# Token rows and expert results by way of a table in device memory, in a two-layer decoder trunk with eight experts

## The chip, the cores and the metric

The kernel runs on 1 core of one Trainium2 chip. The metric is the device time of one execution in microseconds (us), lower is better. A core has TensorE (PE, matrix products), VectorE (DVE), ScalarE (ACT), GpSimd (POOL) and SyncE (SP, which here only issues transfers); they run side by side and meet at semaphores. SBUF is the memory on the chip, PSUM the eight banks into which TensorE writes (`bank[0]` to `bank[7]`).

## What is computed

Two layers: a token mixer and a dense SwiGLU, then a second mixer and eight expert SwiGLUs of which each of the 256 tokens uses two. The part that matters here:

```
def moe_swiglu(h, router_w, exp_w_gate_up, exp_w_down):
    logits = (h @ router_w).astype(jnp.float32)
    top_v, top_i = lax.top_k(logits, TOP_K)              # TOP_K = 2
    gates = jax.nn.softmax(top_v, axis=-1)
    combine = jnp.sum(jax.nn.one_hot(top_i, N_EXPERTS, dtype=jnp.float32) * gates[..., None], axis=-2)
    y = jnp.zeros(h.shape, jnp.float32)
    for e in range(N_EXPERTS):                           # 8
        y = y + combine[..., e:e + 1] * swiglu(h, exp_w_gate_up[e], exp_w_down[e], D_FF_EXPERT)
    return y.astype(h.dtype)                             # h is 256 x 1024, D_FF_EXPERT = 3584
```

## The kernel before, in words

All weights pass once through a ring of six buffers of 128 x 2048 float32 (1024 KB each, a "unit"). SP loads unit n as soon as PE has used unit n - 6 (`load`, L298). ACT copies a landed unit in two halves to `weights_hi` (`split`, L894), DVE subtracts that from the raw unit in two halves to get `weights_lo` (L1268, the subtraction is L1272), and PE then multiplies three times per tile (`passes`, L428: hi by hi, hi by lo, lo by hi).

An expert takes up to 128 tokens at a time (a second round is there for experts with more; it does not run with these inputs). Its 3584 inner columns go in 7 steps of 512. One step (`middle_step`, L838) uses six units on PE: two units of gate columns into `bank[0]`, four transposes of the activations of the step before (`expert_turn`, L812) into `bank[2]`, two units of up columns into `bank[1]`, and two units of the down weights of the step before into `bank[3]` and `bank[4]`, which add up over the seven steps. ACT makes the silu of `bank[0]` (L1202), DVE the product with `bank[1]` (L1714), ACT and DVE the hi and lo parts of the turned activations (L1196 and L1718, `down_lo`).

At the change of experts, three more things stand on PE. Between the last `expert_turn` and the last down product it gathers the next expert's tokens by 16 products with a 0/1 matrix (`gather`, L826; the matrix `pick` is made by DVE, L1676). After the last down product it does the gate product of the next expert's first step. Then, once ACT and DVE have split the expert's result into `y_s` (L1243, L1724), it sends the result back to the tokens by eight products with the turned matrix (L882, L884) into four banks; ACT and DVE scale these by the gates (L1252, L1783) and POOL adds them to `x` (L420). The matrix is turned at the start of the expert (L863). The tokens of an expert stand in the first 128 columns of `hT`; its other 128 hold the turned activations.

## Time and profile before

| | |
|---|---|
| Median of 3 runs | 1476.41 us (1472.98 to 1477.3) |
| The profiled execution | 1473.47 us |
| Its span, first to last instruction | 1471.7 us |
| Granted TensorE clock, mean | 0.995 |
| PE busy | 1428.5 us (97%) |
| DVE busy / ACT busy / POOL busy | 1176.4 (80%) / 984.6 (67%) / 61.3 us (4%) |
| Read from device memory | 419.68 MB, 286 GB/s over the span |

Times in the profile are us from the span's start. The part up to 466 us is the two mixers, the dense feed-forward part (173 to 345 us of it) and the routing; the eight experts take the rest, and the last 12 us are the last expert's products with the turned matrix, the final norm and the output. A busy PE is not a PE at its peak, since the ends of matmuls are modelled; start times are better read than durations.

### The profile page before, as it was taken

The numbers are of one execution on the slowest core, as the hardware profiler recorded it, in microseconds if no ns is written. First come the engines' busy times: TensorE is split into PE (matmuls) and PEld (weight loads), VectorE is DVE, ScalarE is ACT, GpSimd is POOL, SyncE is SP. The second block draws the span as 40 slices with busy tenths as digits, with TensorE's granted clock in tenths as the row PEclk, the third lists the DMA queues.
The fourth block names the chain that finished last, engine by engine and source line by source line (L and its number), as shares of the span: only waits on it lengthen the run. The fifth ranks groups of instructions, "written<-read, shape, count | busy, mean of one in ns | idle before, by whom it ended". The sixth has DMA issues, their size and how long they took to land.

```text
span 1471.7 us, 21342 instructions
## 1 busy us (share of the span) xinstructions
PE 1428.5 (97%) x7345; PEld 1201.4 (82%) x7345; DVE 1176.4 (80%) x1280; ACT 984.6 (67%) x1241; POOL 61.3 (4%) x57
## 2 busy tenths in 40 slices
PE   6999999999998999999999999999999999999997
PEld 5886799998867888888888888888888888888885
DVE  5655644454667899999899899989989989998996
ACT  6455643344555777777777777777777777777774
POOL 2000000000000000200200020020010002001000
PEclk9999999999999999999999999999999999999999
DMA  8450455555413999899899999989989999998993
GB/s 291 159 187 29 144 173 196 173 191 160 164 44 115 373 376 374 310 376 375 315 368 372 337 347 373 375 316 369 374 320 365 376 332 352 375 371 319 365 375 142
DMA packets 190858, 421.11 MB, mean 286 GB/s; under 512 B 6656, under 2 KB 33360, under 8 KB 190832
## 3 DMA queue, kind: packets, MB, share of 16 engines
q1 hardware_dynamic: 190336, 419.55, 78.9%
q10 hardware_dynamic: 288, 1.05, 0.2%
q0 software_dynamic: 208, 0.16, 0.1%
q8 instruction: 17, 0.28, 0.1%
q14 instruction: 9, 0.07, 0.0%
HBM read 419.68 MB, written 1.05 MB: 286 GB/s over the span
## 4 chain that ended last, share of the span: by engine, by line
PE 82%; DVE 8%; issue 5%; ACT 2%; DMA 2%; DVEq 0%; SPq 0%; ACTq 0%
PE bank L430 25%; PE bank L432 25%; PE bank L431 25%; DVE weights_lo L1272 4%; PE bank L833 2%; PE bank L812 1%; DMA weights_raw<-in_exp_w_gate_up 1%; DMA weights_raw<-in_w_in_a 1%; ACT weights_hi L898 1%; ACT swa_scores L1147 0%; DVE expert_y L1783 0%; ACT mem_probs L970 0%; PE bank L450 0%; DVE hT_lo L1718 0%; DVE swa_scores L1569 0%
## 5 line engine op out<-in xcount | busy, mean ns | idle before, releaser
L1272 DVE TENSOR_TENSOR weights_lo<-weights_raw,weights_hi 128x1024 fp32r<-128x1024 f32 (+1 forms) x796 | 955.1, 1247 | 115.7 <-ACT weights_hi L898 112.4
L898 ACT ACTIVATE weights_hi<-weights_raw 128x1024 fp32r<-128x1024 f32 (+1 forms) x796 | 794.2, 1052 | 233.0 <-DMA weights_raw<-in_exp_w_gate_up 118.7
L430 PE MATMUL bank<-weights_hi,hT_hi 128*128 128x512 f32 (+2 forms) x1472 | 578.6, 393 | 11.3 <-DVE weights_lo L1272 5.4
L432 PE MATMUL bank<-weights_lo,hT_hi 128*128 128x512 f32 (+2 forms) x1472 | 571.8, 388 | 0.0
L431 PE MATMUL bank<-weights_hi,hT_lo 128*128 128x512 f32 (+2 forms) x1472 | 570.8, 388 | 0.0
L430 PEld LDWEIGHTS bank<-weights_hi,hT_hi 128*128 128x128 f32 x1472 | 277.2, 188 | 69.6 <-issue 7.9
L432 PEld LDWEIGHTS bank<-weights_lo,hT_hi 128*128 128x128 f32 x1472 | 277.0, 188 | 57.8
L431 PEld LDWEIGHTS bank<-weights_hi,hT_lo 128*128 128x128 f32 x1472 | 277.4, 188 | 54.6
L430 PE MATMUL bank<-hT_hi,weights_hi 128*128 128x256 f32 x384 | 109.2, 284 | 0.6 <-DVE hT_lo L1310 0.6
L432 PE MATMUL bank<-hT_lo,weights_hi 128*128 128x256 f32 x384 | 108.6, 283 | 0.0
L431 PE MATMUL bank<-hT_hi,weights_lo 128*128 128x256 f32 x384 | 108.6, 283 | 0.0
L420 POOL TENSOR_TENSOR x<-expert_y,x 128x512 f32<-128x512 f32 x28 | 52.6, 1899 | 1291.6 <-ACT expert_y L1252 1278.9
L430 PEld LDWEIGHTS bank<-hT_hi,weights_hi 128*128 128x128 f32 x384 | 73.6, 192 | 1.4 <-issue 0.8
L431 PEld LDWEIGHTS bank<-hT_hi,weights_lo 128*128 128x128 f32 x384 | 73.6, 192 | 0.6
L432 PEld LDWEIGHTS bank<-hT_lo,weights_hi 128*128 128x128 f32 x384 | 73.6, 192 | 0.0
L1718 DVE TENSOR_TENSOR hT_lo<-bank,hT_hi 128x512 fp32r<-128x512 f32 x56 | 38.3, 684 | 8.0 <-ACT hT_hi L1196 8.0
L1098 ACT ACTIVATE ffn_aT<-ffn_act 128x512 fp32r<-128x512 f32 x11 | 7.0, 632 | 54.3 <-DVE ffn_act L1483 54.3
L1196 ACT ACTIVATE hT_hi<-bank 128x512 fp32r<-128x512 f32 x56 | 32.5, 580 | 15.1 <-PE bank L812 15.1
L1714 DVE TENSOR_TENSOR expert_act<-expert_silu,bank 128x512 f32<-128x512 f32 x56 | 38.0, 679 | 0.0
L430 PE MATMUL bank<-weights_hi,mT_hi 128*128 128x512 f32 (+1 forms) x96 | 35.0, 365 | 0.5 <-DVE mT_lo L1370 0.5
L1483 DVE TENSOR_TENSOR ffn_act<-ffn_silu,bank 128x512 f32<-128x512 f32 x11 | 7.6, 688 | 34.5 <-PE bank L432 34.5
L432 PE MATMUL bank<-weights_lo,ffn_aT 128*128 128x512 f32 x88 | 34.7, 395 | 0.0
(268 smaller groups left out, 974.9 us busy)
## 6 DMA issues: line engine op xcount, KB each, us to landing
weights_raw<-in_exp_w_gate_up SPq DMA_DIRECT2D x224, 1024.0 KB, 5.1
weights_raw<-in_exp_w_down SPq DMA_DIRECT2D x112, 1024.0 KB, 4.8
weights_raw<-in_ffn_w_gate_up SPq DMA_DIRECT2D x22, 1024.0 KB, 5.0
weights_raw<-in_ffn_w_down SPq DMA_DIRECT2D x11, 1024.0 KB, 4.7
weights_raw<-in_w_in_a SPq DMA_DIRECT2D x9, 1024.0 KB, 6.6
weights_raw<-in_w_out SPq DMA_DIRECT2D x8, 1024.0 KB, 4.8
weights_raw<-in_w_in_b SPq DMA_DIRECT2D x6, 1024.0 KB, 5.0
weights_raw<-in_w_mem_kv SPq DMA_DIRECT2D x4, 1024.0 KB, 10.8
```

The lines of the kernel that those rows point to most:

```text
L420: pool.tensor_tensor(xo, y_scaled[i][:], xo, ALU.add).then_inc(x_added, 1)
L430: mm(psum, st[0], mv[0], start=first, stop=False)
L431: mm(psum, st[1], mv[0], start=False, stop=False)
L432: return mm(psum, st[0], mv[1], start=False, stop=last)
L812: ins = tr(bank[2][:, i * P:(i + 1) * P], e_act[:, i * P:(i + 1) * P], ident[:])
L833: ins = mm(bank[6 + k // 4][:, k % 4 * P:(k % 4 + 1) * P], xn[:, b, k * P:(k + 1) * P], pick[:, b, :], start=(b == 0), stop=(b == 1))
L898: A(whi[n % RING][:, half], raw[n % RING][:, half], ACT.Copy).then_inc(weights_hi, 1)
L1196: A(e_aT[0], bank[2][:].rearrange("p (a b) -> p a b", a=4), ACT.Copy).then_inc(e_hi, 1)
L1272: ins = V.tensor_tensor(wlo[n % RING][:, half], raw[n % RING][:, half], whi[n % RING][:, half].bitcast(F32), SUB)
L1483: V.tensor_tensor(f_act[par][:], f_silu[par][:], bank[5 + 2 * par][:], MUL).then_inc(f_act_ready, 1)
L1714: V.tensor_tensor(e_act[:], e_silu[:], bank[1][:], MUL).then_inc(e_act_ready, 1)
L1718: V.tensor_tensor(e_aT[1], bank[2][:].rearrange("p (a b) -> p a b", a=4), e_aT[0].bitcast(F32), SUB).then_inc(e_lo, 1)
```

## The change

A table `slots` in device memory has 128 rows of 1024 for each expert and round. POOL fills it with zeros during the dense part (16 transfers of 512 KB). After the routing DVE works out, for each token, the two rows of the table that it owns (`slot_ids`), and POOL writes each token's row to both by four indirect transfers of 128 rows. For experts 2 to 8 SP loads the expert's 128 rows as one 512 KB transfer (`tokens_of`), PE turns them by eight transposes (`turn_rows`), and ACT and DVE write their parts into the half of `hT` that the running expert does not use. The gate and up products of the next expert's first step are thereby part of an ordinary step, in which the down product is still the old expert's. The results of experts 1 to 7 are copied from `bank[3]` and `bank[4]` to `y_sb` by ACT and DVE, POOL writes them over the expert's rows of the table, and near the end POOL fetches each token's two rows by four indirect transfers; DVE scales and adds them to `x` in four steps of the last expert (`add`). The last expert still goes the old way, by products with the turned matrix. Within the expert loop DVE subtracts a unit whole (`split_whole`) instead of in halves.

```diff
@@ SP
+            def tokens_of(t):
+                sp.wait_ge(slots_written, 16 * 2 * TB)
+                sp.wait_ge(gathered, t * 2)
+                sp.dma_start(slot_rows[:], slots[bass.ds(t * P, P), :]).then_inc(rows_loaded, 16)
...
+                with sp.Fori(0, NE - 1) as e:
+                    base = sp.snap(e * E_UNITS + first)
+                    steps(1, 4, base, e)
+                    tokens_of(sp.snap(e + (r * NE + 1)))
+                    steps(4, E_STEPS, base, e)
+                    after = sp.snap(base + (E_UNITS - 2))
+                    gate_up(after, U_EXP + 4, sp.snap(e + 1), 0)
+                    down_rows(after + 4, U_EXP + 8, e, E_STEPS - 1)
@@ POOL
+            pool.wait_ge(weights_used, U_FFN)
+            for t in range(NE * ROUNDS):
+                pool.dma_start(slots[t * P:(t + 1) * P, :], zeros[:]).then_inc(zeros_written, 16)
...
+                    pool.indirect_dma_start(slots, at, xn[:, b, :], None).then_inc(slots_written, 16)
...
+            with pool.Fori(0, others) as t:
+                pool.wait_ge(e_y_act, t + 1)
+                pool.wait_ge(e_y_dve, t + 1)
+                pool.dma_start(slots[bass.ds(t * P, P), :], y_sb[:]).then_inc(y_written, 16)
+                pool.wait_ge(y_written, t * 16 + 16)
+                pool.sem_inc(y_free, 1)
...
+                    pool.indirect_dma_start(y_of[b][i][:], None, slots, at).then_inc(y_gathered, 16)
@@ PE
+            def turn_rows(t):
+                pe.wait_ge(rows_loaded, t * 16)
+                for k in range(KT):
+                    ins = tr(bank[6 + k // 4][:, k % 4 * P:(k % 4 + 1) * P], slot_rows[:, k * P:(k + 1) * P], ident[:])
+                    if k % 4 == 3:
+                        ins.then_inc(gathered, 1)
...
+            def step(s, par, first=False, last=False, rows_of=None, gathers=None, y_of_others=None):
+                m = s - 1
                 pe.wait_ge(e_silu_ready, s)
-                expert_gate_up(0, U_EXP + 4, m)
+                expert_gate_up(0, U_EXP + 4, m, par, gathers)
                 pe.wait_ge(e_act_ready, s)
                 expert_turn()
-                expert_gate_up(1, U_EXP + 4, m)
+                if rows_of is not None:
+                    turn_rows(rows_of)
+                expert_gate_up(1, U_EXP + 4, m, par)
                 pe.wait_ge(e_lo, s)
-                expert_down(U_EXP + 8, m, first_of is not None, False)
+                if y_of_others is not None:
+                    pe.wait_ge(e_y_act, y_of_others)
+                    pe.wait_ge(e_y_dve, y_of_others)
+                expert_down(U_EXP + 8, m, first, last)
...
+                step(pe.snap(steps + (E_STEPS - 1)), par, rows_of=None if last else t + 1)
+                if not last:
+                    step(pe.snap(steps + E_STEPS), 1 - par, last=True, gathers=t + 2)
+                    step(pe.snap(steps + (E_STEPS + 1)), 1 - par, first=True, y_of_others=t + 1)
+                    return
@@ DVE
+            def split_whole(n, m):
+                dve.wait_ge(weights_hi, m * 12 + (2 * n + 2))
+                V.tensor_tensor(wlo[n % RING][:], raw[n % RING][:], whi[n % RING][:].bitcast(F32),
+                                SUB).then_inc(weights_lo, 1)
+            def step(s, tokens=None, y_of=None, add=None, ahead=4):
+                m = s - 1
+                split_whole(U_EXP + 8, m)
+                split_whole(U_EXP + 9, m)
+                down_lo(s)
+                if y_of is not None:
+                    dve.wait_ge(y_free, y_of + 1)
+                    dve.wait_ge(weights_used, y_of * (6 * E_STEPS) + (U_EXP + E_UNITS + 4))
+                    V.tensor_copy(y_sb[:, 512:D], bank[4][:]).then_inc(e_y_dve, 1)
+                if tokens is not None:
+                    gathered_lo(*tokens)
+                split_whole(U_EXP + 10, m)
+                split_whole(U_EXP + 11, m)
+                activate(s + 1, U_EXP + 7, m)
+                if add is not None:
...
+                    V.scalar_tensor_tensor(x[:, b, :], y_of_tokens[b][i][:], route[:, 196 + 2 * i + b:197 + 2 * i + b],
+                                           x[:, b, :], MUL, ADD).then_inc(x_final, 1)
```

In the two listings below, `weights_hi_65` and the like are buffers of the ring, and a row with x8 stands for eight instructions. The first place is PE at the end of an expert. Before, the four transposes of the activations (L812) are followed by the gather of the next expert's tokens (L833), then by the last down product:

```order
L432 MATMUL bank<-weights_lo_60,hT_hi 128x512
L869 REGISTER_ALU
L812 MATMUL bank<-ident,expert_act 128x128 x4
L871 REGISTER_ALU
L871 COMPARE_AND_BRANCH
L828 REGISTER_ALU
L833 MATMUL bank<-pick,xn 128x128 x16
L871 UNCONDITIONAL_BRANCH
L436 REGISTER_ALU
L430 MATMUL bank<-weights_hi_61,hT_hi 128x512
```

In the changed kernel the same place, one step earlier in the expert, reads:

```order
L482 MATMUL bank<-weights_lo_56,hT_hi 128x512
L862 MATMUL bank<-ident,expert_act 128x128 x4
L889 ISA
L891 MATMUL bank<-ident,slot_rows 128x128 x8
L486 REGISTER_ALU
L480 MATMUL bank<-weights_hi_63,hT_hi 128x512
```

The 16 products (32 instructions in the trace) have given way to 8 transposes, and an up product of the running expert follows them.

The second place is DVE in the expert loop. Before, a unit is two instructions (the wait is on ACT's half each time):

```order
L1272 TENSOR_TENSOR weights_lo_59<-weights_raw_53,weights_hi_65 128x1024 [waits weights_hi]
L1271 REGISTER_ALU
L1272 TENSOR_TENSOR weights_lo_59<-weights_raw_53,weights_hi_65 128x1024 [waits weights_hi]
L1271 REGISTER_ALU
L1272 TENSOR_TENSOR weights_lo_60<-weights_raw_54,weights_hi_66 128x1024 [waits weights_hi]
```

In the changed kernel, in the step that hands back a result, `expert_aT_155` being the lo part of the turned activations:

```order
L1833 TENSOR_TENSOR weights_lo_59<-weights_raw_53,weights_hi_65 128x2048 [waits weights_hi]
L1832 REGISTER_ALU
L1833 TENSOR_TENSOR weights_lo_60<-weights_raw_54,weights_hi_66 128x2048 [waits weights_hi]
L1821 TENSOR_TENSOR expert_aT_155<-bank,expert_aT_154 128x512 [waits expert_aT_hi]
L1844 REGISTER_ALU
L1845 ISA [waits expert_y_free]
L1846 COPY expert_y<-bank 128x512 [waits weights_used]
```

One instruction now covers a whole unit and waits for both of ACT's halves; the copy of the result stands behind the lo part, ahead of the next units.

The third place is POOL's loop over the experts. Before it adds to `x`:

```order
L420 TENSOR_TENSOR x<-expert_y_144,x 128x512 [waits y_weighted_act]
L420 TENSOR_TENSOR x<-expert_y_145,x 128x512 [waits y_weighted_dve]
L418 REGISTER_ALU
L420 TENSOR_TENSOR x<-expert_y_146,x 128x512 [waits y_weighted_act]
L420 TENSOR_TENSOR x<-expert_y_147,x 128x512 [waits y_weighted_dve]
```

Now it issues transfers only, and the four fetches stand behind the loop:

```order
L463 ISA [waits expert_y_dve,expert_y_act]
L463 DMA slots<-expert_y 128x1024
L464 ISA
L460 ISA [waits y_written]
L460 COMPARE_AND_BRANCH
L470 DMA token_y_147<-slots,slot_ids 128x1024 [waits slots_written]
L470 DMA token_y_149<-slots,slot_ids 128x1024
L470 DMA token_y_148<-slots,slot_ids 128x1024
L470 DMA token_y_150<-slots,slot_ids 128x1024
```

The additions on POOL are gone; DVE makes them in the last expert.

## Rows read from the trace of the kernel before

**Rows 1.** The page: busy us, share of the span and instructions of each engine.
```profile
PE 1428.5 (97%) x7345; PEld 1201.4 (82%) x7345; DVE 1176.4 (80%) x1280; ACT 984.6 (67%) x1241; POOL 61.3 (4%) x57
```

**Rows 2.** The page: the chain that ended last, share of the span by engine.
```profile
PE 82%; DVE 8%; issue 5%; ACT 2%; DMA 2%; DVEq 0%; SPq 0%; ACTq 0%
```

**Rows 3.** Busy time in stretches: steps of one expert, a boundary, the dense part.
```profile
core 0: us, PE busy (x) PEld busy (x) DVE busy (x) ACT busy (x) POOL busy (x), PEclk, DMA share, GB/s
980.00:1080.00 100.00, 99.64 (x451) 82.10 (x450) 93.59 (x88) 77.00 (x84) 3.27 (x2) 1.00 1.01 370
1080.00:1104.00 24.00, 24.00 (x126) 20.42 (x125) 20.39 (x22) 16.81 (x22) 4.23 (x3) 1.00 0.80 292
173.00:345.00 172.00, 172.00 (x1232) 162.33 (x1230) 86.00 (x82) 69.39 (x80) 0.00 (x0) 1.00 0.54 183
```

**Rows 4.** PE's own waits, 466 to 1453 us: total us, times, longest.
```profile
PE bank L430 <- DVE hT_lo L1718: 2.5, 7, 0.4
PE bank L833 <- DVE pick L1676: 1.1, 1, 1.1
```

**Rows 5.** SP's waits, 957 to 1205 us: total us, times, longest.
```profile
SPq L304 <- PE bank L432: 189.7, 84, 6.0
```

**Rows 6.** The chain in order of time: two gathers (start us, us).
```profile
1081.00 3.57 PE bank L833 x32
...
1205.05 3.57 PE bank L833 x32
```

**Rows 7.** PE's timeline (start us, us) at a boundary, and two later steps.
```profile
1080.40 0.60 PE L812 MATMUL bank<-ident,expert_act 128*128 128x128 f32 x4
1080.83 3.74 PE L833 MATMUL bank<-pick,xn 128*128 128x128 f32 x32
1084.33 0.48 PE L430 MATMUL bank<-weights_hi,hT_hi 128*128 128x512 f32 x1
...
1095.35 0.40 PE L882 MATMUL bank<-mT_hi,pickT 128*128 128x512 f32 x1
...
1097.21 0.39 PE L430 MATMUL bank<-weights_hi,hT_hi 128*128 128x512 f32 x1
...
1142.64 0.60 PE L812 MATMUL bank<-ident,expert_act 128*128 128x128 f32 x4
...
1159.45 0.60 PE L812 MATMUL bank<-ident,expert_act 128*128 128x128 f32 x4
```

**Rows 8.** Timelines of ACT, DVE and PE in the step of 1159.45 us.
```profile
1159.13 2.01 ACT L898 ACTIVATE weights_hi<-weights_raw 128x1024 fp32r<-128x1024 f32 x2 [0.56 <-DMA weights_raw<-in_exp_w_down]
...
1160.22 2.36 DVE L1272 TENSOR_TENSOR weights_lo<-weights_raw,weights_hi 128x1024 fp32r<-128x1024 f32 x2 [0.21 <-ACT weights_hi L898]
1162.50 0.68 DVE L1718 TENSOR_TENSOR hT_lo<-bank,hT_hi 128x512 fp32r<-128x512 f32 x1
...
1165.38 0.39 PE L430 MATMUL bank<-weights_hi,hT_hi 128*128 128x512 f32 x1
```

**Rows 9.** Transfers by kind: count, KB each, median us from issue to landing.
```profile
weights_raw<-in_exp_w_down SPq DMA_DIRECT2D x112, 1024.0 KB, 4.8
...
weights_raw<-in_ffn_w_down SPq DMA_DIRECT2D x11, 1024.0 KB, 4.7
...
out_x<-out_sb SPq DMA_DIRECT2D x2, 512.0 KB, 2.6
...
router_raw<-in_router_w POOLq DMA_DIRECT2D x1, 32.0 KB, 6.7
```

**Rows 10.** Timelines of DVE and PE between the routing and the first expert.
```profile
462.93 1.28 DVE L1631 SCALAR_TENSOR_TENSOR xn<-x,stats,expert_gain 128x1024 f32<-128x1024 f32 x1
...
469.41 0.17 DVE L1689 RECIPROCAL route<-route 128x2 f32<-128x2 f32 x1
469.61 0.16 DVE L1690 TENSOR_TENSOR route<-route 128x2 f32<-128x2 f32 x1
...
471.36 0.69 DVE L1707 TENSOR_TENSOR hT_lo<-bank,hT_hi 128x512 fp32r<-128x512 f32 x1 [0.51 <-DVE route L1699]
...
472.11 0.50 PE L430 MATMUL bank<-weights_hi,hT_hi 128*128 128x512 f32 x1 [0.55 <-DVE hT_lo L1707]
```

More of the change, by code:

```diff
@@ L349, in _, with gate_up, down_rows, steps @@
-            load_experts(0)
+            def gate_up(n, slot_n, e, j):
+                for i, (c0, k0) in enumerate(((0, 0), (0, 4), (F_EXP, 0), (F_EXP, 4))):
+                    src = exp_w_gate_up[0, e, k0 * P:(k0 + 4) * P, bass.ds(j * E_STEP + c0, E_STEP)]
+                    load(n + i, slot_n + i, src.rearrange("(k p) c -> p k c", p=P))
+            def down_rows(n, slot_n, e, j):
+                for u in range(2):
+                    load(n + u, slot_n + u, down[e, j, u])
+            def steps(first, end, base, e):
+                with sp.Fori(first, end) as j:
+                    n = sp.snap(base + j * 6 - 2)
+                    gate_up(n, U_EXP + 4, e, j)
+                    down_rows(n + 4, U_EXP + 8, e, j - 1)
@@ L886, in _ @@
                         ins.then_inc(scattered, 1)
+            gather_first()
+            expert_gate_up(0, U_EXP, 0, 0, 1)
+            expert_gate_up(1, U_EXP, 0, 0)
+            pe.wait_ge(routed, 1)
+            rounds = pe.value_load(rounds_i[0:1, 0:1], min_val=1, max_val=ROUNDS)
+            pairs = pe.snap(rounds * (NE // 2) - 1)
+            step(1, 0, first=True)
+            with pe.Fori(0, pairs) as pair:
+                for par in range(2):
+                    expert(pe.snap(pair * 2 + par), par, False)
+            final = pe.value_load(rounds_i[0:1, 1:2], min_val=NE - 2, max_val=ROUNDS * NE - 2)
+            expert(final, 0, False)
+            expert(pe.snap(final + 1), 1, True)
         @block.scalar
@@ new lines, in _ @@
+            nc.scalar.preload_act_table(ACT.Silu)
+            gathered_hi(1, 0)
+            feed(2)
+            act.wait_ge(weights_used, U_EXP + 2)
+            A(e_silu[:], bank[0][:], ACT.Silu).then_inc(e_silu_ready, 1)
+            feed(2)
+            act.wait_ge(routed, 1)
+            rounds = act.value_load(rounds_i[0:1, 0:1], min_val=1, max_val=ROUNDS)
+            pairs = act.snap(rounds * (NE // 2) - 1)
+            step(1)
+            with act.Fori(0, pairs) as pair:
+                for par in range(2):
+                    expert(act.snap(pair * 2 + par), par, False)
@@ new lines, in _, with expert @@
+            y_of_tokens = y_of
+            def expert(t, par, last):
+                steps = dve.snap(t * E_STEPS)
+                if last:
+                    make_pick(t)
+                    for b in range(TB):
+                        ins = V.tensor_copy(gate_now[:, b:b + 1], route[:, bass.ds(t + (128 + 16 * b), 1)])
+                    then(ins)
+                    step(dve.snap(steps + 2))
+                    for j in range(3, E_STEPS):
+                        step(dve.snap(steps + j), add=j - 3, ahead=2 if j == E_STEPS - 1 else 4)
+                    down_lo(steps + E_STEPS)
+                    output_lo(0)
+                    output_lo(1)
+                    return
+                with dve.Fori(2, E_STEPS - 1) as j:
+                    step(dve.snap(steps + j))
+                step(dve.snap(steps + (E_STEPS - 1)), tokens=(t + 2, 1 - par))
+                step(dve.snap(steps + E_STEPS))
+                step(dve.snap(steps + (E_STEPS + 1)), y_of=t)
```

319 lines of the change are left out of this document (147 added, 172 removed).

## The prediction

> **What bounds the kernel now.** I read the page first: PE is busy for 97% of the span [rows 1] and carries 82% of the chain that ended last [rows 2]. That alone does not say that PE is the limit, since transfers are close behind, so I read the expert loop by stretches. Over 100 us of one expert's steps PE has no gap and the DMA engines show a share of 1.01 at 370 GB/s; in the 24 us around a change of experts PE is still full, but DMA falls to 0.80 and 292 GB/s [rows 3]. So the boundary is PE's own time, and the loads rest meanwhile. The waits agree: in nearly 1000 us PE waits 2.5 us for the turned activations and 1.1 us for the matrix [rows 4], while SP waits 189.7 of 248 us for PE to free a buffer [rows 5]. The work that sets the end is therefore the row of PE instructions, and what the change is worth is what it takes out of that row, less what it makes PE wait.
>
> **Size of a boundary.** From one gather to the next a whole expert takes 1205.05 - 1081.00 = 124.05 us [rows 6]. An undisturbed step takes 1159.45 - 1142.64 = 16.81 us [rows 7]; seven make 117.67. A boundary thus costs 6.38 us beyond its steps. Of this the gather is 1084.33 - 1080.83 = 3.50 us and the products that return the result 1097.21 - 1095.35 = 1.86 us [rows 7]; the other 1.02 us are the two transposes of the matrix, the changes between kinds of product and the short wait of [rows 4]. There are seven boundaries: 44.7 us.
>
> **What the change adds to PE.** Eight transposes per boundary. Four of the same shape take 1080.83 - 1080.40 = 0.43 us, the change of kind included [rows 7], so eight cost at most 0.86 and, from the gather's 32 instructions in 3.50 us, hardly over 0.88. I take 0.8; seven make 5.6 us. The gate and up products of the next expert's first step stay as many as they were. The last expert's way out is unchanged.
>
> **The start of the experts.** DVE now does about a dozen small operations on the routing ahead of its first token subtraction: two more before the round count, nine for the row numbers, two for the gates. One that waits for the one before starts 0.20 us after it (469.41 to 469.61); those that don't wait cost less. PE's first expert product waits for that subtraction, which itself waits for the end of the routing arithmetic [rows 10]. An estimate from these rows is 11 x 0.2 = 2.2 us, all on the path. Bounds: 1 us and 3.5 us.
>
> **What is hidden.** (a) The 16 zero writes, 8.4 MB, are issued when the dense part begins. The DMA share there is 0.54 at 183 GB/s [rows 3], and a unit lasts PE 1.05 MB / 183 GB/s = 5.7 us, so with six buffers it is 34 us from a load's issue to the buffer's release; less 4.7 to land [rows 9], 5.7 in use and some 10 for the splits, a unit stands ready for over 10 us. At the 370 GB/s of the steps the zeros are 23 us of DMA time. I take nothing; with no sharing at all the cost would be 23 - 10 = 13 us.
> (b) POOL's additions go, which no one on the path waited for.
> (c) DVE's whole-unit subtraction is at most the 2.36 us of two halves [rows 8], but starts after ACT's second half. In the step of [rows 8] ACT ends the second down unit at 1161.14; DVE ended it at 1162.58 and the lo part of the activations at 1163.18, and PE began the down product at 1165.38: 2.2 us to spare. With the whole instruction the lo part ends at about 1161.2 + 2.36 + 0.68 = 1164.2, with 1.2 us to spare. In the step with the copy of the result another 0.68 us (a 128x512 operation, [rows 8]) is also waited for, which leaves 0.5 us. It is cover, but thin: whatever delays that unit by more becomes a wait of PE.
> (d) Each expert's rows in and result out are 0.52 MB each. A 512 KB transfer lands in 2.6 us [rows 9], about 1.4 us of it moving at 370 GB/s. Either can push a unit back by 1.4 us, against the 1.2 and 0.5 us of (c). I take 0.35 us per boundary, 2.5 us in all (bounds 0 and 1.4 each, 10 us).
> (e) The four indirect writes at the start (2.1 MB, 5.7 us at that rate) fall into the time when all six buffers are full; the four fetches at the end fall into the second and third step of the last expert and can delay a unit by up to 5.7 us, but spread out. Together I take 0.5 us (bounds 0 and 9).
> (f) DVE's four additions of 1.28 us [rows 10] lie one per step in the last expert. DVE is 94% busy there now [rows 3] with POOL in its way at times; in a plain step it would be near 6 x 2.3 + 2 x 0.68 = 15.2 of 16.81 us, so 1.28 us just fits. No cost.
>
> **Is there room in DMA?** An expert is 42 units of 1024 KB, 44.04 MB, and 1.05 MB more now, in 117.67 + 0.8 + 0.35 = 118.8 us: 379 GB/s, where a plain step moves six units in 16.81 us, 374 GB/s. I hold that there is, because a down unit lands in 4.8 us in the experts and in 4.7 us in the dense part [rows 9], where DMA is half idle: nothing queues. The Trainium skill (DMA: Bandwidth & Descriptors, Specifications) puts the limit of device memory for one core at about 358 GB/s. The trace does not agree: it moved 370 GB/s for 100 us.
>
> **The sum.** 1471.7 - 44.7 + 5.6 + 2.2 + 2.5 + 0.5 = 1437.8 us of span. The profiled execution took 1.8 us more than its span, so 1439.6, say 1440. That execution is 2.9 us under the median of the runs shown, so the same change against the median would be 1442.5; I keep 1440.
>
> **The rivals.**
> *DMA becomes the bound.* For it: a share of 1.01 [rows 3] and no more rest at boundaries. Against it: the landing times [rows 9]. If the rate cannot pass that of a plain step, 374 GB/s, an expert takes 45.09 / 0.374 = 120.6 us, 1.8 more than I say, so 1440 + 7 x 1.8 = 1453; at the 370 GB/s of [rows 3] 121.9 us, so 1462. A ceiling under 363 GB/s would make the change a loss. By the skill's 358 an expert would take 125.9 us and the run 1490.
> *The lo part comes late in every step.* If the whole subtraction takes 1.7 us longer than (c) says, say by sharing a port or waiting longer for ACT, PE waits 0.5 us in each of some 50 steps: 1465. For it: only 1.2 us of room. Against: the halves took no longer than 2.36 us together in plain steps [rows 8].
> *Slower: the indirect transfers crawl.* No row shows one. If their rows went through one DMA engine instead of 16, the 1.4 us of moving 512 KB would be 22 us, four of them 90 us. At the start SP's queue stands behind `slots_written` after 22 units, some 44 us into the first expert, and with it all weights; at the end DVE's third step of the last expert waits for the fetches, some 37 us after POOL can start them, and all splits stand behind that. Less about 5 us that the buffers bridge at each, this is 41 + 48 = 89 us: 1529. It outweighs the gain from about 62 us for four transfers on. For it: POOL's small transfers took 6.7 us for 32 KB [rows 9]. Against: those were queued behind each other at the start. The Trainium skill (SBUF — State Buffer, Who interferes with whom) adds that descriptors of transfers issued from GpSimd can be held up while DVE runs in a two-port mode; no run here shows a POOL transfer beside a busy DVE.
> *Nothing gained.* It would need PE to wait 4.8 us at each boundary for something new; the tokens are turned half a step before they are used, and rows are loaded three steps ahead, so I see no candidate but the first two rivals.
>
> **Chances.** Forecast, 1430 to 1447: 0.74. DMA bound, 1447 to 1462: 0.10. Late lo part, 1447 to 1470: 0.07. Indirect transfers crawl enough to lose: 0.05. DMA ceiling low enough to lose: 0.02. No change: 0.02. A range of 1430 to 1454 takes in half of the two middle rivals and the bounds of (d) and (e): about 0.82. Differences under 0.3% (4 us) can't be told from no change; so faster 0.91, same 0.02, slower 0.07.
>
> **What would show it.** Right: PE's steps stay at 16.81 us; from the first step of one expert to that of the next about 118.8 us; 8 transposes in about 0.8 us and no gather but the first; DMA near 375 GB/s without the dips; the first expert product 2 us later after the routing; the down product waiting for the lo part or the copies by less than half a us, only at boundaries. Wrong: landing times that grow through an expert (DMA); a wait for `expert_aT` in every step (DVE); SP or DVE standing still for tens of us at `slots_written` or `y_gathered` (indirect transfers); gaps in the dense part (zeros).

## The result, and the profile after

| | before | after |
|---|---|---|
| Median of the runs | 1475.79 us (1472.98 to 1477.3) | 1463.8 us (1462.24 to 1469.5) |
| The profiled execution / its span | 1473.47 / 1471.7 us | 1469.5 / 1467.8 us |
| Ratio to before | | 0.9926, 95% interval [0.9913, 0.9939] |

The change made the kernel 0.7% faster, by 12 us. The prediction said 1440 us, in a range of 1430 to 1454: a third of the forecast gain came. The profiled execution of after is the slowest of its four runs, so its losses below are somewhat larger than those of the median.

The page, part 1 and the chain's share by engine, beside [rows 1, 2]:

```profile
PE 1410.8 (96%) x7107; PEld 1174.6 (80%) x7107; DVE 1122.0 (76%) x922; ACT 970.9 (66%) x1213; POOL 35.0 (2%) x61
```
```profile
PE 87%; DMA 5%; DVE 4%; ACT 2%; issue 2%; SPq 0%; ACTq 0%; DVEq 0%
```

PE's busy time fell by 17.7 us, not by the 39 that the sum took out of it, and DMA rose from 2% to 5% of the chain. The stretches, beside [rows 3]: one full expert, then the head of the experts, the first expert's first step, and the start of the last expert.

```profile
core 0: us, PE busy (x) PEld busy (x) DVE busy (x) ACT busy (x) POOL busy (x), PEclk, DMA share, GB/s
844.00:964.00 120.00, 120.00 (x544) 98.38 (x542) 105.73 (x60) 91.92 (x102) 0.53 (x1) 1.00 1.02 376
...
466.00:494.00 28.00, 25.43 (x116) 22.24 (x117) 17.90 (x50) 10.81 (x13) 4.96 (x4) 0.83 0.58 213
494.00:515.00 21.00, 18.53 (x77) 14.80 (x75) 17.69 (x11) 15.33 (x18) 0.00 (x0) 0.92 0.89 327
1342.00:1367.00 25.00, 19.55 (x81) 15.32 (x79) 18.93 (x15) 15.45 (x18) 8.40 (x5) 0.86 0.94 333
```

The dips of DMA at the boundaries are gone (a share of 1.02 for the whole 120 us, at 376 GB/s) and PE has no gap there. PE's idle time is at the two ends of the experts, about 2.5 us or more in each of these three stretches, and there the granted clock falls to 0.83, 0.92 and 0.86.

**The boundary is what was forecast.** PE's timeline from one expert's first step to the next (start us, us):

```profile
1083.64 0.60 PE L862 MATMUL bank<-ident,expert_act 128*128 128x128 f32 x4
...
1185.60 0.60 PE L862 MATMUL bank<-ident,expert_act 128*128 128x128 f32 x4
1186.04 1.04 PE L891 MATMUL bank<-ident,slot_rows 128*128 128x128 f32 x8
...
1203.47 0.60 PE L862 MATMUL bank<-ident,expert_act 128*128 128x128 f32 x4
```

1203.47 - 1083.64 = 119.83 us against 124.05 [rows 6] and a forecast of 118.8. The step with the eight row transposes takes 1203.47 - 1185.60 = 17.87. The other six of this expert take (1185.60 - 1083.64) / 6 = 16.99 each, where before an undisturbed step took 16.81 [rows 7]. So the transposes cost 0.88, and every step 0.18 more than it did.

**Where the 0.18 us sit.** The first of the 24 down products of a step, the first of its second half and the product behind the last:

```profile
1140.54 0.39 PE L480 MATMUL bank<-weights_hi,expert_aT 128*128 128x512 f32 x1
...
1143.34 0.39 PE L480 MATMUL bank<-weights_hi,expert_aT 128*128 128x512 f32 x1
...
1146.13 0.40 PE L480 MATMUL bank<-weights_hi,hT_hi 128*128 128x512 f32 x1
```

(1146.13 - 1140.54) / 24 = 0.233 us for each, without a wait; the products with `hT` in the same step are spaced 0.227 us. 24 x 0.006 = 0.14 us, most of the 0.18. The change gave the turned activations a tile of their own, `expert_aT`, where before they were a part of `hT`.

**PE's waits**, 470 to 1450 us (total us, times, longest), beside [rows 4]:

```profile
PE bank L480 <- DVE expert_aT L1821: 6.8, 6, 2.5
PE bank L920 <- DVE pick L1755: 4.8, 1, 4.8
PE bank L480 <- DVE expert_y L1846: 1.3, 2, 0.7
```

Three are new: for the lo part of the turned activations, for the last expert's `pick` and for the copy of a result (`expert_y`). SP still waits mostly for PE, beside [rows 5] (957 to 1205 us):

```profile
SPq L311 <- PE bank L482: 184.5, 87, 3.5
```

**The first expert step** takes 21.28 us from one set of transposes to the next. The chain in order of time, and then PE's timeline:

```profile
488.71 8.65 DMA weights_raw<-in_exp_w_down
497.42 0.94 issue
498.36 1.05 ACT weights_hi L968
499.43 2.29 DVE weights_lo L1833
501.73 0.61 DVE expert_aT L1821
```
```profile
499.52 0.39 PE L482 MATMUL bank<-weights_lo,hT_hi 128*128 128x512 f32 x1
502.38 0.50 PE L480 MATMUL bank<-weights_hi,expert_aT 128*128 128x512 f32 x1 [2.47 <-DVE expert_aT L1821]
...
503.46 0.63 PE L480 MATMUL bank<-weights_hi,expert_aT 128*128 128x512 f32 x1
503.88 0.63 PE L481 MATMUL bank<-weights_hi,expert_aT 128*128 128x512 f32 x1
```

The loads fall behind beside the four indirect writes (POOL issued them at 475.4 to 479.3): those issued from 480 to 496 us land after 8.5 to 9.0 us, where before it was 4.9 to 6.3. A load that lands after 8.65 us makes the second down unit late, DVE turns the activations only behind that unit, and PE stops for 2.47 us. Then the granted clock falls to its lower level, 1.2 instead of 2.4 GHz (0.55 on average from 502.5 to 506.0): products are spaced 0.43 us until 506.0. So a wait of 2.5 us cost 4.3.

**The last expert's start** has a step of 25.05 us. The timelines of DVE and PE:

```profile
1356.15 2.29 DVE L1833 TENSOR_TENSOR weights_lo<-weights_raw,weights_hi 128x2048 fp32r<-128x2048 f32 x1 [0.93 <-ACT weights_hi L968]
1358.36 0.48 DVE L1755 TENSOR_SCALAR pick<-iota,route 128x128 f32<-128x128 f32 x2
```
```profile
1358.89 0.69 PE L920 MATMUL bank<-ident,pick 128*128 128x128 f32 x2 [4.77 <-DVE pick L1755]
...
1360.24 0.63 PE L482 MATMUL bank<-weights_lo,hT_hi 128*128 128x512 f32 x1
1360.67 0.63 PE L480 MATMUL bank<-weights_hi,hT_hi 128*128 128x512 f32 x1
```

DVE makes the last `pick` behind the units that it splits ahead, and PE has nothing else to do until it comes; again products at 0.43 us follow (granted clock 0.50 from 1359.2 to 1363.0). The same step has a wait of 0.7 us for the copy of the result. Then come the four fetches, issued from 1356.2 on, and a step of 19.30.

**Transfers**, beside [rows 9] (count, KB each, median us to landing):

```profile
weights_raw<-in_exp_w_gate_up SPq DMA_DIRECT2D x224, 1024.0 KB, 5.2
weights_raw<-in_exp_w_down SPq DMA_DIRECT2D x112, 1024.0 KB, 5.0
...
slots<-zeros POOLq DMA_DIRECT2D x16, 512.0 KB, 13.0
```
```profile
slot_rows<-slots SPq DMA_DIRECT2D x7, 512.0 KB, 5.5
slots<-expert_y POOLq DMA_DIRECT2D x7, 512.0 KB, 4.3
slots<-xn,slot_ids POOLq DMA_INDIRECT x4, 4.6
token_y<-slots,slot_ids POOLq DMA_INDIRECT x4, 5.9
```

The indirect transfers are about as fast as the plain ones here, and nothing crawls; in f2 below both kinds of them take 8.3 us at median. Median landings of the weights grew by at most 0.2 us.

**The cover that the prediction named.** In an undisturbed step DVE's timeline reads:

```profile
1136.41 2.29 DVE L1833 TENSOR_TENSOR weights_lo<-weights_raw,weights_hi 128x2048 fp32r<-128x2048 f32 x1 [0.32 <-ACT weights_hi L968]
1138.62 0.68 DVE L1821 TENSOR_TENSOR expert_aT<-bank,expert_aT 128x512 fp32r<-128x512 f32 x1
```

The lo part ends at 1139.30 and PE needs it at 1140.54: 1.24 us, against 2.2 before [rows 8]. Over the 55 steps this cover is 0.8 to 1.4 us mostly, and 2.1 in the step with the row transposes, but under 0.3 in eleven, eight of them within three steps of a result's going out. Beside the write of a result at 1226.3, for example, two loads landed after 7.2 and 7.1 us.

### The profile page after: what moved, and what is told of

Same layout as the page of the kernel before. It is cut to its first block, busy times and chain, and to the rows that moved or that the text cites. A ratio compares the mean times of both kernels' runs of the same rounds, so it can differ in the third digit from the quotient of the medians.

```text
span 1467.8 us, 19841 instructions
## 1 busy us (share of the span) xinstructions
PE 1410.8 (96%) x7107; PEld 1174.6 (80%) x7107; DVE 1122.0 (76%) x922; ACT 970.9 (66%) x1213; POOL 35.0 (2%) x61
## 4 chain that ended last, share of the span: by engine, by line
PE 87%; DMA 5%; DVE 4%; ACT 2%; issue 2%; SPq 0%; ACTq 0%; DVEq 0%
PE bank L480 27%; PE bank L481 27%; PE bank L482 27%; DMA weights_raw<-in_exp_w_down 3%; PE bank L862 1%; DMA weights_raw<-in_w_in_a 1%; ACT weights_hi L968 1%; ACT mem_probs L1040 1%; ACT swa_scores L1217 0%; DMA weights_raw<-in_exp_w_gate_up 0%; PE bank L891 0%; PE bank L500 0%; DVE weights_lo L1833 0%; DVE expert_aT L1821 0%; PE bank L835 0%
## 5 line engine op out<-in xcount | busy, mean ns | idle before, releaser
L1833 DVE TENSOR_TENSOR weights_lo<-weights_raw,weights_hi 128x2048 fp32r<-128x2048 f32 x328 | 750.1, 2291 | 120.8 <-ACT weights_hi L968 119.7
L480 PE MATMUL bank<-weights_hi,hT_hi 128*128 128x512 f32 (+2 forms) x1024 | 403.6, 394 | 8.2 <-DVE weights_lo L1351 6.0
L481 PE MATMUL bank<-weights_hi,hT_lo 128*128 128x512 f32 (+2 forms) x1024 | 397.5, 388 | 0.0
L482 PE MATMUL bank<-weights_lo,hT_hi 128*128 128x512 f32 (+2 forms) x1024 | 397.4, 388 | 0.0
L481 PEld LDWEIGHTS bank<-weights_hi,hT_lo 128*128 128x128 f32 x1024 | 193.4, 189 | 37.2
L1351 DVE TENSOR_TENSOR weights_lo<-weights_raw,weights_hi 128x1024 fp32r<-128x1024 f32 (+1 forms) x140 | 161.3, 1205 | 64.9 <-ACT weights_hi L968 64.7
L480 PE MATMUL bank<-weights_hi,expert_aT 128*128 128x512 f32 x448 | 178.4, 398 | 9.7 <-DVE expert_aT L1821 8.3
L481 PE MATMUL bank<-weights_hi,expert_aT 128*128 128x512 f32 x448 | 179.0, 400 | 0.0
L482 PE MATMUL bank<-weights_lo,expert_aT 128*128 128x512 f32 x448 | 176.5, 394 | 0.0
L480 PEld LDWEIGHTS bank<-weights_hi,expert_aT 128*128 128x128 f32 x448 | 84.5, 189 | 35.3 <-DVE weights_lo L1833 6.5
L482 PEld LDWEIGHTS bank<-weights_lo,expert_aT 128*128 128x128 f32 x448 | 84.4, 188 | 20.3
L481 PEld LDWEIGHTS bank<-weights_hi,expert_aT 128*128 128x128 f32 x448 | 84.5, 189 | 19.2
```

What stands on the lines that cost most here:

```text
L480: mm(psum, st[0], mv[0], start=first, stop=False)
L481: mm(psum, st[1], mv[0], start=False, stop=False)
L482: return mm(psum, st[0], mv[1], start=False, stop=last)
L1351: ins = V.tensor_tensor(wlo[n % RING][:, half], raw[n % RING][:, half], whi[n % RING][:, half].bitcast(F32), SUB)
L1833: V.tensor_tensor(wlo[n % RING][:], raw[n % RING][:], whi[n % RING][:].bitcast(F32), SUB).then_inc(weights_lo, 1)
```

## The experiments

Each group of kernels ran beside runs of before on the same chip (medians 1476.49, 1475.94, 1476.15 and 1474.85 us); times are medians, the brackets 95% intervals of the ratio to before. Step lengths are from one set of four transposes of `expert_act` to the next.

**p1_own_tile** (before, with the turned activations in a tile at byte 194048):

```diff
-        e_aT = [hT[h][:, 0:4, P:TOK] for h in range(2)]
+        e_aT = [sb_at(f"expert_aT{h}", [P, 4, P], F32R, E0 + 18432 + 2048 * h) for h in range(2)]
```

> The kernel before, with one edit: the turned activations get a packed tile of their own in the region behind the small tiles (as the changed kernel has it) instead of a strided half of hT; here that region begins at a multiple of 128 bytes, in the changed kernel 32 bytes past a multiple of 64. In the changed kernel a step takes 16.99 us instead of 16.81, all of it in the 24 down products. Theory far: tiles in that region are slower to load for PE. It expects steps of 16.99 us here and some 10 us more than before. Theory packed: a packed tile with its hi and lo parts 2048 bytes apart is slower than a strided one. It expects the same 10 us more. Theory align: only the odd 32 bytes cost. It expects steps of 16.81 us and no change to before (within 3 us).

1484.05 us, ratio 1.0055 [1.0038, 1.0071]; steps of 16.98 us. A tile of its own slows the kernel before by 7.6 us, without anything else of the change. *Far* and *packed* both expect this; *align* as it was put (only the odd 32 bytes) does not.

**b1_near_packed** (after, the tile packed beside `mT` at byte 143488) and **b3_aligned** (after, the whole buffer moved up so that the tile lies at 194176):

```diff
-        e_aT = [sb_at(f"expert_aT{h}", [P, 4, P], F32R, E0 + 18432 + 2048 * h) for h in range(2)]
+        e_aT = [sb_at(f"expert_aT{h}", [P, 4, P], F32R, mT_at + 4096 + 2048 * h) for h in range(2)]
--- b3_aligned
-        E0 = place[0]
+        E0 = (place[0] + 127) // 128 * 128
```

> The changed kernel, with the packed tiles of the turned activations moved to the free half of the mT tiles, at a multiple of 128 bytes. Theory far and theory align: steps of 16.81 us instead of 16.99, 9 to 10 us less than the changed kernel (about 1454). Theory packed: no change (16.99 us, about 1463).

> The changed kernel, with the region behind the small tiles rounded up to a multiple of 128 bytes, nothing else. Theory align: steps of 16.81 us, 9 to 10 us less than the changed kernel (about 1454). Theories far and packed: no change (16.99 us, about 1463).

1463.21 us, 0.9918 [0.9902, 0.9935], steps of 16.79; and 1462.21 us, 0.9913 [0.9884, 0.9941], steps of 16.81. So packing is not the cause, and a move of 96 bytes is enough. But the 1454 us that went with these steps did not come, the time hardly fell: PE's waits for `expert_aT` rose from 6.8 us to 8.8 and 10.3 (9 waits each). What the steps gave was waited for elsewhere. The first step took 18.60 and 21.36 us here, and 18.34 in c_early_pick below, which leaves it as it is: its loss differs between executions.

**p2_phase** (as p1, with the hi part 128 and the lo part 256 bytes above a multiple of 512):

```diff
-        e_aT = [sb_at(f"expert_aT{h}", [P, 4, P], F32R, E0 + 18432 + 2048 * h) for h in range(2)]
+        e_aT = [sb_at(f"expert_aT{h}", [P, 4, P], F32R, E0 + 18432 + (128, 2304)[h]) for h in range(2)]
```

> The kernel before with the turned activations in a tile of their own, as in p1_own_tile (byte 194048, a multiple of 512, steps of 16.98 us), but moved up: the hi part begins 128 bytes above a multiple of 512, the lo part 256 bytes. Theory 'phase' (the place within 512 bytes decides what a 128 by 512 product with this stationary costs): the products of the hi part (lines L480 and L482) are spaced 0.2267 us, as from hT; if 256 is a slow place like 0, the products of line L481's kind cost 6 to 7 ns more each and the steps are 16.84 to 16.87 us, otherwise 16.81; 1475 to 1478 us. Rival 'far' (any place in that part of the buffer is slow): steps of 16.98 us and 1483 to 1486 us.

1480.66 us, 1.0036 [1.0022, 1.005]; steps of 16.92. PE's timeline:

```profile
1012.91 0.40 PE L430 MATMUL bank<-weights_hi,expert_aT 128*128 128x512 f32 x1
1013.14 0.40 PE L431 MATMUL bank<-weights_hi,expert_aT 128*128 128x512 f32 x1
1013.38 0.39 PE L432 MATMUL bank<-weights_lo,expert_aT 128*128 128x512 f32 x1
1013.60 0.40 PE L430 MATMUL bank<-weights_hi,expert_aT 128*128 128x512 f32 x1
```

From a product of the hi part to the next of the hi part (L432 to L430) it is 0.227 us on average, as with `hT`; into and out of the lo part (L431) 0.232 and 0.234. So "far" falls: the hi part lies in the same region and costs nothing. The step grew by 0.11, not 0.03 to 0.06, because the spacings on both sides of the lo product are longer, and the time lies between the two theories' ranges. Quick was 128 (also `hT`, b1, b3), slow 0, 32 and 256 modulo 512; 384 was not tried, so 128 modulo 256 fits these runs as well, and why it is so stays open. A second tile shows the same: the dense part's `ffn_aT` lies in the region that b3 moves, and the products that read it are spaced 0.232 us in before (0 modulo 512), 0.233 in after (32) and 0.228 in b3 and f2 (128).

**c_early_pick** (after, the last `pick` made one expert earlier):

```diff
@@ DVE expert
                 if last:
-                    make_pick(t)
                     for b in range(TB):
@@ DVE
+            make_pick(dve.snap(final + 1))
             expert(final, 0, False)
             expert(dve.snap(final + 1), 1, True)
```

> The changed kernel, with the last expert's matrix made by DVE one expert earlier, ahead of the seventh expert's steps. In the changed kernel DVE makes it behind the splits that it does ahead, PE waits 4.8 us for it, its granted clock then falls to 0.5 for 6.8 us, and that step takes 25.05 us instead of 17. Theory late matrix: the step falls to about 17 us, the next ones are undisturbed, and the run is 8 to 10 us shorter than the changed kernel. Rival, fetches: the four indirect fetches at the same time hold up the weights anyway, so that PE loses most of this to late weights instead: a gain under 3 us.

1463.87 us, 0.9925 [0.9907, 0.9943]. The first three steps of the last expert are 18.18, 17.75 and 22.58 instead of 25.05, 17.00 and 19.30 us: 7.5 instead of 10.4 us too much. The wait for `pick` is gone, the loss stays, now behind weights that are late beside the fetches (ACT waits 21.2 us for loads from 1330 to 1400 us). That is the rival's outcome.

**r_order** (after, activations turned ahead of the second down unit, on both engines):

```diff
@@ ACT step
                 split(U_EXP + 8, m)
-                split(U_EXP + 9, m)
                 down_hi(s)
+                split(U_EXP + 9, m)
@@ DVE step
                 split_whole(U_EXP + 8, m)
-                split_whole(U_EXP + 9, m)
                 down_lo(s)
+                split_whole(U_EXP + 9, m)
```

> One edit to the changed kernel: in every expert step ScalarE and VectorE turn and split the activations for the down product ahead of the second down unit, not behind it. Theory 'thin cover' (the lo part of the turned activations stands behind a unit that is not needed until 2.7 us later, so a late load stops TensorE for nothing): TensorE's waits for expert_aT on line L1821, 6.8 us in 6 waits in the changed kernel, fall below 1.5 us, the first step of the expert phase falls from 21.28 to under 19 us, and the steps of 17.4 to 18.2 us away from the boundaries return to 16.99; 1456 to 1460 us. Rival 'loads' (the units themselves are late, since the transfers leave no spare): the same microseconds are then waited for at the first use of a down unit, and the time stays at 1462 to 1465 us. Both expect steps of 16.99 us, since the tile keeps its place.

1460.7 us, 0.9892 [0.9874, 0.991]: 3 us, just short of the theory's range. The first step is 16.99 us. PE's waits:

```profile
PE bank L920 <- DVE pick L1755: 5.3, 1, 5.3
PE bank L480 <- DVE expert_y L1846: 3.4, 7, 2.0
...
PE bank L480 <- DVE expert_aT L1821: 1.5, 1, 1.5
```

The waits for `expert_aT` fell from 6 to 1, but the copy of the result, which I had left behind the second unit, is now waited for at all seven boundaries; the longest of these waits made a step of 20.81 us.

**e_spread** (after, early pick; scatters and fetches one by one, and the load of an expert's rows one step later):

```diff
@@ POOL
+                    pool.wait_ge(weights_used, U_EXP + 3 + 4 * (2 * b + i))
                     pool.indirect_dma_start(slots, at, xn[:, b, :], None).then_inc(slots_written, 16)
...
+                        pool.wait_ge(weights_used, pool.snap(others * E_UNITS + (U_EXP + 7 + 6 * (2 * i + b))))
...
                     pool.indirect_dma_start(y_of[b][i][:], None, slots, at).then_inc(y_gathered, 16)
```

> The changed kernel with the last expert's pick made one expert earlier and the eight big indirect transfers spread: the four scatters of the token rows go out one by one over some 15 units of the first expert, and the four fetches of the results one by one over some 24 units of the last. Theory 'bursts' (four transfers of 512 KB at once push the weight loads back by more than the slack, and TensorE's stop then lowers its clock): the first step falls from 21.28 to about 17.5 us, the three long steps of the last expert from 7.5 to 10.4 us too much to under 2 us; 1450 to 1455 us. Rival 'bytes' (the DMA engines have nothing to spare, so the same bytes cost the same wherever they lie, 512 KB at 376 GB/s is 1.39 us each, 11 us for eight): spread losses of about 11 us in all, 1461 to 1465 us.

1464.65 us, 0.9926 [0.9906, 0.9945]. The rival's time, outside the theory's range. The steps of 21.28 and 25.05 us are gone, but many became 17.3 to 19.3; the waits for `expert_aT` are 14, of 12.0 us together.

**g_ids** (after, row numbers and gate weights worked out after the first expert products were fed):

```diff
@@ DVE
-            (row numbers, then gate weights, ahead of gathered_lo)
             gathered_lo(1, 0)
-            feed(3)
+            feed(2)
+            (row numbers)
+            feed(1)
             activate(1, U_EXP + 3, 0)
...
             step(1)
+            (gate weights)
```

> The changed kernel with VectorE's row numbers and gate weights worked out after the first expert products have been fed, not ahead of them. Theory 'serial head' (the 2.1 us of small operations stand on the path to the first expert product, and the longer stop lowers TensorE's clock for longer): the first expert product starts 2 to 4 us earlier, against the gather before it; 1459 to 1462 us. Rival 'absorbed' (the first expert step waits for its weights anyway, so a product that starts earlier only waits longer there): the first step grows by what the head loses, 1463 to 1465 us.

1470.6 us, 0.9963 [0.995, 0.9975]: 7 us slower than after, outside both. Counted from the start of the gather, the first transposes of the experts came 2.2 us earlier, as the theory has it, but the first step grew to 23.74 us and the last expert's to 27.03. Why it lost more than the head gave is not settled.

**f_all** (r_order, e_spread, g_ids and b3_aligned in one kernel):

> All of it in one kernel: the turned activations' tile at an address of 128 modulo 512, the order of r_order, the spread and the early pick of e_spread, the head of g_ids. Theory (the five losses are separate and add up: 9 to 10 us of the steps, 4 to 5 of the first step, 8 to 10 of the last expert, 2 to 3 of the head, 3 to 5 of wobbles): steps of 16.80 us nearly throughout, 1436 to 1446 us. Rival 'one ceiling' (the transfers set a floor for the whole expert phase, and what is mended in one place is waited for in another): not below 1453 us.

1446.1 us, 0.9796 [0.9778, 0.9815]. It sits at the theory's upper bound, and well below the rival's 1453, while the four, added up from their own runs, would have lost 3 us against after. They work on each other.

**n_no_order** (f_all without the order of r_order; DVE's part, ACT's likewise):

```diff
                 split_whole(U_EXP + 8, m)
+                split_whole(U_EXP + 9, m)
                 down_lo(s)
-                split_whole(U_EXP + 9, m)
```

> f_all with one of its parts undone: the activations are turned and split behind the second down unit again, as in the changed kernel. Theory 'thin cover' (the other mends cannot show while every late load stops TensorE): the waits for expert_aT come back to 8 to 12 us and the time to 1456 to 1462 us, more than the 3 us that the order gave by itself. Rival 'additive': 1448 to 1450 us, 3 us above f_all.

1456.86 us, 0.9857 [0.9822, 0.9891]; runs from 1451 to 1464. This is within the theory's range: the order is worth 10.8 us here and 3.1 alone. PE's waits:

```profile
PE bank L485 <- DVE expert_aT L1788: 14.3, 15, 1.9
PE bank L485 <- DVE expert_y L1813: 4.8, 3, 3.4
```

**f2** (f_all, with the copy of the result ahead of the second unit too, and the last step's activation ahead of its last splits):

```diff
@@ DVE step (and the like in ACT's)
                 down_lo(s)
-                split_whole(U_EXP + 9, m)
                 if y_of is not None:
...
                     V.tensor_copy(y_sb[:, 512:D], bank[4][:]).then_inc(e_y_dve, 1)
+                split_whole(U_EXP + 9, m)
```

> f_all with the result's copy ahead of the second down unit too (its 0.5 us wait at each of seven boundaries, line L1813), and in the last step the activation and the last add taken round the splits. Theory: the steps of 17.30 us return to 16.81 and the last 12.51 to 11.4 us, 4 to 5 us in all: 1440 to 1443 us, where the prediction's sum lay. Rival 'thin elsewhere': the wait moves to the down units, 1444 to 1447 us.

1439.32 us (1435.36 to 1440.39), 0.9753 [0.9737, 0.9769]: faster than before by 36.8 us and than after by 24. Steps are 16.81 us at the boundaries too, 17.67 with the row transposes. Longer are one of 18.61 us in the first expert, where DVE's gate weights now stand ahead of a split that PE comes to wait for, and four of 16.94 to 17.27 in the last. PE's waits above 0.2 us in the experts, and the stretch of one expert:

```profile
PE bank L485 <- DVE expert_aT L1788: 3.0, 2, 1.5
PE bank L943 <- DVE mT_lo L1794: 1.5, 1, 1.5
```
```profile
844.00:964.00 120.00, 120.00 (x548) 99.42 (x547) 107.16 (x62) 93.01 (x104) 0.53 (x1) 1.00 1.02 381
```

**h_no_ids** and **s_no_spread** (f2 without one part each: row numbers and gate weights ahead of the first products; transfers in bursts, of which the lines for the writes and the fetches):

```diff
-                    pool.wait_ge(weights_used, U_EXP + 3 + 4 * (2 * b + i))
                     pool.indirect_dma_start(slots, at, xn[:, b, :], None).then_inc(slots_written, 16)
...
-                        pool.wait_ge(weights_used, pool.snap(others * E_UNITS + (U_EXP + 7 + 6 * (2 * i + b))))
```

> f2 with the row numbers and gate weights ahead of the first expert products again, as in the changed kernel. Theory 'serial head': 2 to 4 us above f2, in the time to the first expert product. Rival 'late scatters cost more' (it is the delay of the scatters that made g_ids slower): the same as f2 or 1 to 4 us below it.

> f2 with the four scatters together and the four fetches together again (the early pick is kept). Theory 'bursts': 8 to 14 us above f2, in the first one or two steps and in three steps of the last expert. Rival 'cover is all' (with the order mended, the loads have slack enough for a burst): at most 3 us above f2.

1440.48 us, 0.9762 [0.9745, 0.9778], and 1441.48 us, 0.9766 [0.9749, 0.9782]. Neither part matters much once the order is mended: 1.2 us, less than the theory's 2 to 4, and 2.2 us; the runs of the three kernels overlap, so neither difference is clear of noise. The bursts still make steps of 18.71, 18.92 and 20.23 us, but no more. "Cover is all", at most 3 us, holds.

**u_unaligned** (f2 with the tile at the changed kernel's place) and **m_order_place** (after, with order, copy and place mended, and f2's order in the last step); in the first the line is

```diff
-        E0 = (place[0] + 127) // 128 * 128
+        E0 = place[0]
```

> f2 with the turned activations' tile left at the changed kernel's address (32 modulo 512). Theory 'place costs 0.18 us in every step': steps of 16.99 us, 55 of them, 9 to 10 us above f2, 1448 to 1450 us. Rival 'hidden' (b3_aligned gained only 1.6 us, so a faster step is given back to the loads): at most 3 us above f2.

> The changed kernel with only two mends: the order of r_order with the result's copy ahead of the second down unit as well, and the tile at 128 modulo 512. The pick, the scatters, the fetches and the row numbers stay as in the changed kernel. Theory (order and place are the step that failed, and what is left is the late pick and a burst or two): 1446 to 1450 us, with one long step of about 25 us in the last expert. Rival 'all five parts are needed': not below 1453 us.

1447.75 us, 0.9812 [0.9795, 0.9828], and 1445.3 us, 0.9797 [0.978, 0.9813]. In f2 the place is worth 8.4 us, nearly its full 55 x 0.18 (over 1 us of the 8.4 is `ffn_aT` in the dense part); in after it was worth 1.6. Order and place together give 18.5 of the 24.5 us between after and f2. In m_order_place all steps are at 16.8 or 17.67 us but one of 24.96, the late pick:

```profile
PE bank L920 <- DVE pick L1755: 6.2, 1, 6.2
```

It has both bursts, and none of its other steps shows them.

## Why the prediction was wrong

The direction held, and so did the mechanism at the boundary; three steps of the sum failed. The profiled execution spans 1467.8 us, the sum 1437.8. From the first transposes of `expert_act` to the last, the step lengths tell where the 30 us went: 9.9 us in the 0.18 of every step, 4.3 in the first step, 10.4 in the last expert, 4.7 in other steps of up to 18.22 us and 0.5 in the row transposes. The first transposes came another 2.8 us later than the sum has them. Against all this stand the 3.0 us of (d) and (e).

- *The boundary's items, 44.7 us.* Right: there is no gather and no product of a result between experts. The eight transposes cost 0.88 us, not 0.8.
- *"PE's steps stay at 16.81 us."* Wrong, and the first failure: 16.99. The list of what the change adds to PE named eight transposes and not that 24 products of each step read another tile. With the rest mended this is 8.4 us (f2 against u_unaligned). The rows of before do not show it, since there the activations lay in `hT`; p1 shows it without the rest of the change, and b1, b3 and p2 show that the tile's address decides.
- *(c), the cover.* Its size was right, 1.24 us against 1.2. It was called thin, but the price of it was left to (d).
- *(d), 2.5 us for rows and results, and (e), 0.5 us for the indirect transfers.* Mis-sized, the second failure: 4.3 us in the first step, 4.7 in the others and 2.3 in the step of 19.30 against 3.0 in the sum. The 2.6 us to land that (d) takes from [rows 9] are those of the output, behind the last weights; beside the weights the 512 KB took 5.5 and 4.3 us. A transfer did push a unit back as said, but the delay runs on over several units (covers under 0.3 us for several steps), as a full expert leaves DMA little time to catch up (a share of 1.02). The latest of them stopped PE through the activations that stand behind the second down unit (r_order and n_no_order show this), and after a longer stop products ran at the lower clock. Order and place together are worth 18.5 us (m_order_place), so if the place is worth its 8.4 there as well, about 10 us fall to this, and it also ate what the place alone would have given (b1, b3).
- *"The last expert's way out is unchanged."* The third failure: its way in was not. The `pick` now made behind DVE's splits stops PE for 4.8 us and makes a step of 25.05 us. It costs about 8 us by itself: in m_order_place this step is 24.96 us, in f2, with the pick made earlier, 17.08. The medians of the two differ by only 6.0 us, since f2 loses 3 us in its other long steps, which m_order_place does not have.
- *The start, 2.2 us.* Its size was about right. The gather and the first expert product, before and then after:

```profile
466.36 5.20 PE L833 MATMUL bank<-pick,xn 128*128 128x128 f32 x32 [1.06 <-DVE pick L1676]
472.11 0.50 PE L430 MATMUL bank<-weights_hi,hT_hi 128*128 128x512 f32 x1 [0.55 <-DVE hT_lo L1707]
```
```profile
469.96 6.48 PE L882 MATMUL bank<-pick,xn 128*128 128x128 f32 x32 [1.06 <-DVE pick L1755]
477.35 0.50 PE L480 MATMUL bank<-weights_hi,hT_hi 128*128 128x512 f32 x1 [0.91 <-DVE hT_lo L1810]
```

  From the gather's start to the product it is 7.39 us instead of 5.75, so the added operations cost 1.64 us. The slower gather (granted clock 0.60 in the 17 us from 460, 0.80 before) adds nothing to that: in r_order it took 5.25 us, and the product came after 7.40. The product is 5.2 us later than [rows 10] have it, but 3.6 of these lie ahead of the gather, and they are not ascribed to the change: in p1, which has no part of it there, the gather starts 2.7 us later than in before. In some runs, after and p1 among them, the granted clock was 0.79 from 398 to 406 us, where before has 1.00.
- *(a), (b), (f).* Nothing to see of the zeros in the dense part, where PE's unit ends move by under 1 us; m_order_place has DVE's additions in steps of 16.79 to 16.81 us, so they cost nothing.

Of the rivals, *DMA becomes the bound* is refuted as a rate: f2 moved 381 GB/s for 120 us without a gap on PE, above every ceiling that the rival considered. The Trainium skill (DMA: Bandwidth & Descriptors, Specifications) puts the limit of device memory for one core at about 358 GB/s. The traces do not agree: 376 and 381 GB/s for 120 us in after and f2. *The lo part comes late in every step* is refuted as put (plain steps have 1.2 us) and right in kind: it came late around the bursts. *The indirect transfers crawl* is refuted: median landings of 4.6 and 5.9 us here and 8.3 in f2, far from 22. By the Trainium skill (SBUF — State Buffer, Who interferes with whom) descriptors of POOL's transfers can be held up while DVE runs in a two-port mode. No trace here shows DVE's mode, but a delay beside DVE does show: three of POOL's eight issues in after took 2.0 to 3.1 us instead of 0.9 to 1.0, all beside a subtraction of weights (one beside such a subtraction took 0.95), and in all fourteen runs with these transfers no issue clear of one took more than 1.04. That DVE is the cause is not shown.

That f2 comes to 1439.3, within 1 us of the forecast, is luck and does not make the sum right: f2 also mends the head, and none of its mends was in the change.

## What to carry to other kernels

Before a change takes slack out of one stage, list what is queued behind a late-arriving item without needing it, and move that ahead; here two lines' order was worth 3 us alone and 11 with the rest mended, so mends that share a bottleneck should be tried together and then undone one by one. Cost a moved operand as well as a moved instruction: a tile at a new address can change the cost of every product that reads it. Look for the one-time steps (first, last) separately: a plain average of a loop never shows them.

## What the hardware showed unasked

- The cost of a 128x512 product depended on the byte address of its 128x128 stationary tile: 0.227 us at 128 modulo 512, 0.232 to 0.234 us at 0, 32 and 256 (`expert_aT` in p1, p2, b1, b3, after; `ffn_aT` likewise, 0.228 against 0.232 and 0.233).
- A core's DMA engines moved 376 to 381 GB/s for 120 us at a stretch, with median landings of 1024 KB growing from 5.1 and 4.8 us (before) to 5.9 and 5.8 us (f2).
- After PE had stood still for 2.5 and 4.8 us the granted clock was 0.5 (1.2 GHz), and its products were spaced 0.43 instead of 0.23 us for some us. A wait of 2.47 us cost a step 4.3 us; from the product ahead of the wait of 4.77 us to the step's end it took 7.1 us more than in a plain step, the two transposes of `pick` included.
